# The first expert step's token rows: by selection products instead of a gather

## The diff under test

Ahead of the loop `slot_tokens`, the gather and `turn_rows` go. In their place `select_rows` multiplies the token rows on chip by the selection matrix, 8 column blocks by 3 token blocks, straight into the PSUM banks that `turn_rows` wrote. It stands behind six of the eight `ple_rows` instead of behind four, and ScalarE copies its result ahead of its last two copies of `pw`. Within the loop the gathers stay; their counts are one lower. The third load ahead, and the selection matrix of the second step, now wait for the selection products. The wait for all `pw` copies moves from the start of a step to its down products.

```diff
@@ -50,6 +50,7 @@
 AHEAD = 4
 NWIN = 20
 NWOUT = 8
+PLE_FIRST = 6
 
 MOE_SLOT = [8, 4, 5, 6, 7, 9, 10, 11, 3, 0, 1, 2]
 
@@ -424,6 +425,7 @@
             sp.wait_ge(utok_psum, 3)
             load_ahead(1)
             sp.wait_ge(u_stored, 32)
+            sp.wait_ge(xg_psum, 1)
             load_ahead(2)
             sp.wait_ge(pw_ready, KD)
             for i in range(2):
@@ -598,12 +600,10 @@
                     .then_inc(xgt_loaded, 16)
 
             pool.wait_ge(u_stored, 32)
-            pool.wait_ge(tok_ready, 1)
-            gather_rows()
             pool.wait_ge(routes, 1)
             end = pool.value_load(nsteps[0:1, 1:2], min_val=PAIRS + 1, max_val=PAIRS * MAXQ + 1)
             with pool.Fori(1, end) as step:
-                pool.wait_ge(tok_ready, step + 1)
+                pool.wait_ge(tok_ready, step)
                 pool.wait_ge(xg_psum, step)
                 pool.sem_inc(pool_self, 1)
                 gather_rows()
@@ -817,12 +817,12 @@
                 if j == 2:
                     act.wait_ge(r_dve, 2)
                     a.activation(e2, t1, ACT.Exp).then_inc(r_act, 1)
+                if j == PLE_FIRST:
+                    act.wait_ge(xg_psum, 1)
+                    a.activation(xg.rearrange("p (b c) n -> p b (c n)", b=2), ps[:, 5:7, :], ACT.Copy).then_inc(xg_ready, 1)
                 act.wait_ge(pw_psum, j + 1)
                 a.activation(pw[:, j, :], ps[:, 3 + j % 2, 0:T], ACT.Copy).then_inc(pw_ready, 1)
             load_table(ACT.Silu)
-
-            act.wait_ge(xg_psum, 1)
-            a.activation(xg.rearrange("p (b c) n -> p b (c n)", b=2), ps[:, 5:7, :], ACT.Copy).then_inc(xg_ready, 1)
             act.wait_ge(routes, 1)
             end = act.value_load(nsteps[0:1, 1:2], min_val=PAIRS + 1, max_val=PAIRS * MAXQ + 1)
             steps = act.value_load(nsteps[0:1, 0:1], min_val=PAIRS, max_val=PAIRS * MAXQ)
@@ -1109,23 +1109,27 @@
                 ins.then_inc(xg_psum, 1)
 
 
-            ple_rows(2)
-            ple_rows(3)
+            def select_rows():
+
+                for c in range(KD):
+                    for t, (_, tn) in enumerate(TOK):
+                        ins = mm(ps[:, 5 + c // 4, (c % 4) * P:(c % 4 + 1) * P], utok[0:tn, t, c * P:(c + 1) * P],
+                                 sel[0:tn, t, :], start=(t == 0), stop=(t == 2))
+                ins.then_inc(xg_psum, 1)
+
+            for j in range(2, PLE_FIRST):
+                ple_rows(j)
             pe.wait_ge(utok_ready, 3)
             pe.wait_ge(sel_ready, 1)
-            slot_tokens()
-            for j in range(4, KD):
+            select_rows()
+            for j in range(PLE_FIRST, KD):
                 ple_rows(j)
-            pe.wait_ge(tok_ready, 1)
-            pe.wait_ge(xgt_loaded, 16)
-            turn_rows()
             pe.wait_ge(routes, 1)
             end = pe.value_load(nsteps[0:1, 1:2], min_val=PAIRS + 1, max_val=PAIRS * MAXQ + 1)
             steps = pe.value_load(nsteps[0:1, 0:1], min_val=PAIRS, max_val=PAIRS * MAXQ)
             def expert_step(step, landed, gate_tiles):
 
                 pe.wait_ge(xg_ready, step)
-                pe.wait_ge(pw_ready, KD)
                 pe.wait_ge(selt_ready, step)
 
                 for gu in range(2):
@@ -1160,6 +1164,7 @@
                     ins = tr(ps[:, 2, k * P:(k + 1) * P], hid[:, k * P:(k + 1) * P], ident[:, :])
                 ins.then_inc(hidt_psum, 1)
                 pe.wait_ge(hidt_ready, step)
+                pe.wait_ge(pw_ready, KD)
                 for hf in range(2):
                     for k in range(2):
                         for o in range(2):
@@ -1176,8 +1181,8 @@
                                 elif k == 1 and hf == 1 and e == 1:
                                     ins.then_inc(y_done[0], 1)
 
-                pe.wait_ge(tok_ready, step + 1)
-                pe.wait_ge(xgt_loaded, 16 * step + 16)
+                pe.wait_ge(tok_ready, step)
+                pe.wait_ge(xgt_loaded, 16 * step)
                 turn_rows()
 
                 pe.wait_ge(selt_ready, step + 1)
@@ -1585,7 +1590,6 @@
                 dve.wait_ge(tok_psum, n)
                 v.tensor_copy(slot_tok[:, 0:1], ps[:, 5, 0:1]).then_inc(tok_ready, 1)
 
-            keep_tokens(1)
             dve.wait_ge(r_act, 1)
             link(v.tensor_reduce(gsum, gexp, AX.X, ALU.add))
             dve.wait_ge(r_act, 2)
@@ -1611,11 +1615,11 @@
                 v.tensor_scalar(gs1, gs1, -2.0 * CAP, None, ALU.add)
                 v.tensor_scalar(gs2, gs2, -2.0 * CAP, None, ALU.add).then_inc(sel_steps, 1)
                 dve.wait_ge(sel_steps, step * 3 - 1)
-                dve.wait_ge(tok_psum, step)
+                dve.wait_ge(xg_psum, step)
                 make_sel().then_inc(sel_steps, 1)
                 dve.wait_ge(sel_steps, step * 3)
                 add_sel().then_inc(sel_ready, 1)
-                keep_tokens(step + 1)
+                keep_tokens(step)
                 dve.wait_ge(silu_ready, step)
                 dve.wait_ge(up_done, step)
                 v.tensor_tensor(hid, silu_e, ps[:, 1, :], ALU.mult).then_inc(hid_ready, 1)
```

## The program it belongs to

```python
def hier_moe(u, ...):
    t = u.reshape(-1, shp[-1])
    ...
    combine = jnp.sum(jax.nn.one_hot(eid, N_EXPERTS, dtype=jnp.float32) * wts[..., None], axis=1).astype(u.dtype)
    out = jnp.zeros_like(t)
    for e in range(N_EXPERTS):
        hdn = jax.nn.silu(t @ w_gate_e[e]) * (t @ w_up_e[e])
        out = out + combine[:, e:e + 1] * (hdn @ w_down_e[e])
    return out.reshape(shp)

# afterwards, in the layer:
h = h + (p.astype(h.dtype) @ w_ple) * jax.nn.sigmoid(rmsnorm(h, g_ple) @ w_ple_gate)
```

## The kernel as it stood

| | before |
|---|---|
| time, median of 3 | 606.64 us (606.27 to 607.57) |
| profiled execution, time / span | 605.79 us / 604.1 us |
| TensorE products busy | 543.0 us (90%) |
| VectorE / ScalarE / GpSimd busy | 263.2 / 162.5 / 87.6 us |
| moved by the DMA engines | 164.21 MB, mean 272 GB/s |
| gathers of token rows | 9, median 8.5 us from issue to landing |

### Its profile

The page is one execution under the profiler, slowest core; times in us unless marked ns, Lnnn a source line. Parts: engine busy times, 40 slices in busy tenths (PEclk is TensorE's granted clock), DMA queues, the critical chain, the costliest instruction groups (busy, mean ns, idle before and its releaser), DMA issues.

```text
span 604.1 us, 7591 instructions
## 1 busy us (share of the span) xinstructions
PE 543.0 (90%) x2743; PEld 351.1 (58%) x2743; DVE 263.2 (44%) x783; ACT 162.5 (27%) x381; POOL 87.6 (15%) x104
## 2 busy tenths in 40 slices
PE   5999999998767778999983999999999999999994
PEld 3888888875545656888771343434343434353782
DVE  1799789413477676101262032414040404040553
ACT  3211211131488683222242010101010101010543
POOL 4000156123144540030000000000000000000000
PEclk9999999998879787999997999999999999999997
DMA  8733444379868858595095399999999999999201
GB/s 339 250 139 141 145 162 167 121 52 236 272 212 255 266 206 314 234 344 237 14 391 189 105 414 423 423 420 422 420 422 420 423 420 422 422 419 422 119 0 72
DMA packets 35755, 164.21 MB, mean 272 GB/s; under 512 B 6456, under 2 KB 12936, under 8 KB 19472
## 3 DMA queue, kind: packets, MB, share of 16 engines
q1 hardware_dynamic: 25104, 139.69, 59.3%
q0 software_dynamic: 6080, 21.80, 11.8%
q10 hardware_dynamic: 4544, 2.37, 1.4%
HBM read 153.43 MB, written 8.26 MB: 268 GB/s over the span
## 4 chain that ended last, share of the span: by engine, by line
PE 78%; DVE 8%; DMA 5%; ACT 4%; issue 3%; SPq 2%; POOL 1%; DVEq 0%; POOLq 0%; ACTq 0%
PE ps L1146 19%; PE ps L922 18%; PE ps L1022 10%; PE ps L1171 10%; PE ps L1208 5%; PE ps L1189 4%; DMA ring<-glu 2%; DVE xraw_s L1422 2%; PE ps L1108 2%; PE ps L913 2%; SPq L374 1%; DMA xbc<-u_rows,slot_tok 1%; DMA ring<-bc_rows 1%; PE ps L1102 1%; PE ps L944 1%
## 5 line engine op out<-in xcount | busy, mean ns | idle before, releaser
L922 PE MATMUL ps<-u,ring 128*128 128x264 f32 x640 | 145.0, 389 | 0.0
L922 PEld LDWEIGHTS ps<-u,ring 128*128 128x128 f32 x640 | 122.6, 192 | 21.6 <-issue 0.4
L1146 PE MATMUL ps<-ring,xraw 128*64 128x512 f32 x480 | 108.4, 605 | 1.1 <-ACT xraw L825 1.1
L1146 PEld LDWEIGHTS ps<-ring,xraw 128*64 128x64 f32 x480 | 33.6, 139 | 65.3 <-issue 63.7
L1171 PE MATMUL ps<-ring,xraw 128*64 128x512 f32 x256 | 57.6, 596 | 5.5 <-ACT xraw L834 5.5
L1627 DVE TENSOR_TENSOR h<-h,ps 128x264 f32<-128x264 f32 x64 | 27.5, 429 | 79.5 <-PE ps L1189 78.6
L1022 PE MATMUL ps<-cat,ring 128*128 128x264 f32 x256 | 60.6, 400 | 1.6 <-DVE cat L1472 1.6
L1022 PEld LDWEIGHTS ps<-cat,ring 128*128 128x128 f32 x256 | 50.4, 198 | 11.5 <-issue 2.4
L596 POOL DMA_INDIRECT xbc<-u_rows,slot_tok x9 | 8.5, 948 | 266.7 <-DVE slot_tok L1586 216.9
L1171 PEld LDWEIGHTS ps<-ring,xraw 128*64 128x64 f32 x256 | 17.8, 137 | 40.1 <-issue 32.0
L522 POOL TENSOR_TENSOR glu<-asg 128x256 f32<-128x256 f32 x8 | 21.4, 2671 | 94.1 <-ACT asg L670 94.1
(11 more groups left out here) (281 smaller groups left out, 610.2 us busy)
## 6 DMA issues: line engine op xcount, KB each, us to landing
ring<-in_w_moe SPq DMA_DIRECT2D x92, 1024.0 KB, 14.6
ring<-in_w_in SPq DMA_DIRECT2D x20, 1024.0 KB, 5.2
ring<-in_w_out SPq DMA_DIRECT2D x8, 1024.0 KB, 6.5
ring<-in_state_s POOLq DMA_DIRECT2D x8, 512.0 KB, 9.5
out_h_s_out<-ring POOLq DMA_DIRECT2D x8, 512.0 KB, 6.2
ring<-in_w_pleg SPq DMA_DIRECT2D x4, 1024.0 KB, 22.2
asg<-acs_rows ACTq DMA_DIRECT2D x8, 256.0 KB, 4.3
glu<-bc_rows POOLq DMA_DIRECT2D x4, 512.0 KB, 6.0
```

Source lines behind the costliest of these rows:

```text
L922: ins = mm(ps[:, BANK[n], 0:T], wv[:, k, q * P:(q + 1) * P], u[:, k, :], start=(k == 0), stop=(k == KD - 1))
L1146: ins = mm(ps[e * CAP:(e + 1) * CAP, gu, :], xg[:, 4 * hf + k, e * CAP:(e + 1) * CAP], wk, start=(hf == 0 and k == 0), stop=(hf == 1 and k ...
```

## A guess before measuring

It took the kernel to stand on the gather's chain ahead of the first gate product: 6.6 us from starting that product earlier plus 2.1 us from the full clock, 8.7 us, giving 598.0 us, range 596.0 to 600.0.

## Timing with the edit

Run time went down by 1.2%.

| | before | after |
|---|---|---|
| time, median | 606.50 us (606.27 to 607.57, 4 executions) | 598.93 us (596.46 to 601.92, 4 executions) |
| ratio to before, 95% interval | | 0.9875 (0.983 to 0.9919) |
| profiled execution, time / span | 605.79 / 604.1 us | 596.46 / 594.7 us |
| gathers of token rows | 9 | 8 |

A forecast was written before the change was run, and what follows sets the result against it.

The forecast's parts named there:

- The wait: Ahead of the first expert step: without gather and turning, the first gate product begins near 322.7 us, 6.6 us earlier.
- the price of the 24 selection products: Ahead of the first gate product: priced by columns at an estimated 0.216 us each, 5.2 us for 24, ending at 319.7 us.
- The start and the end of that term: Selection products start at 314.5 us after seven side products; behind them two more side pairs (1.8 us) run to 321.5 us.
- TensorE's reads of the step count: Just ahead of the first gate product: register reads, an estimated 1.2 us not hidden.
- The clock: First 32 gate products: full clock expected since TensorE no longer rests long before them, another 2.1 us gained.
- The way to slower: Selection products at half clock, 0.89 us each, end at 335.9 us, step 9 us late, about 616 us; slower 0.02.
- the sum of 8.7 us: Whole kernel: first gate product 6.6 us earlier plus 2.1 us from the full clock.
- The stream of weights: Steady steps: transfers full at 421 GB/s, but started by tiles step 1 releases, so they move forward and return no gain.
- the token numbers leading to the gather: Ahead of step 1: one chain from its token numbers to a gather landing in 8.49 us, then turning, copying and gates.

## Afterwards

### Why the prediction was right, and where its terms were off

**The main cause.** The prediction said that the kernel would gain by taking the gather out of the chain ahead of the first expert step, 598.0 us after 606.6 us. It was 598.93 us against 606.50 us, ratio 0.9875 (0.983 to 0.9919), and in a second series 601.86 against 608.14 us, ratio 0.9903 (0.9864 to 0.9943). The cause is the wait for that gather and the low clock that came with it. With the gather put back beside the selection products, unused and waited for by none of them, the kernel took 600.25 us; with the same gather waited for, 618.63 us, when the kernel before took 608.14 us. The two kernels differ only in where that landing is waited for. The 18.4 us between them are more than the gain, since in the second the selection products ran at the low clock behind the wait (15.03 instead of 8.24 us); in the kernel before only the short turning of the rows (1.95 us) and part of the gate products did. So these two runs show the cause, and its size here is read from the traces of the two kernels, as follows.

**The wait.** From the start of ScalarE's copies of the token rows, just ahead of the change, to the first gate product it took 24.37 us before and 20.02 us after, and in a second trace 20.03 us: 4.35 us less, where the prediction had 6.6 us. The step that failed is the price of the 24 selection products. It was taken by moving columns from products of 264 columns, 5.2 us; they took 8.24 us, 0.343 us each. A product of these shapes is two records in the profile, and each loads 128 columns of weights; with 64 instead of 128 moving columns they did not become cheaper by half, but took 9.79 us with a clock that fell on the way, and an estimated 7 us (48 records of about 0.145 us) had it stayed full. The Trainium skill, page "TensorE: Matmul & The Clock Gate", section "LDWEIGHTS (loading the stationary operand)", says that the time of a weight load goes by the columns of the weights and not by their rows. The trace agrees: in the kernel after, the weight loads of the selection products took 183 ns with the 8 rows of the sample tokens and 190 ns with 128 rows, so for its loads the third of the products that sums over 8 tokens costs as much as the others. The rows, of the kernel after, are these (count | busy us, mean ns | idle us):

```profile
L1116 PEld LDWEIGHTS ps<-xbc 128*128 128x128 f32 x32 | 4.3, 190 | 0.9
L1116 PEld LDWEIGHTS ps<-xbc 8*128 8x128 f32 x16 | 2.3, 183 | 1.0
```

**The start and the end of that term.** The products were to begin 9.6 us after the copies of the rows (314.5 us in the trace before); they began 9.80 us after. The prediction then added 1.2 us for TensorE's reads of the step count; the first gate product followed the last side product (of `p @ W_ple`) at once (319.91 + 1.98 = 321.89 us), so these reads are hidden, and this gives back 1.2 of the 3.0 us that the products cost more.

**The clock.** The prediction expected 2.1 us back in the first 32 gate products once TensorE did not stand idle ahead of them. They went from 9.17 to 7.02 us, 2.15 us, with the granted clock of 326 to 338.4 us up from 0.70 to 1.00. That this is the idle time's doing was shown on the kernel before: with unused products put into the wait, the granted clock was 1.00 behind the wait, the rows were turned in 0.89 instead of 1.95 us and the gates took 7.09 instead of 9.17 us. The time of that kernel, 606.54 us, ratio 0.9989 (0.9961 to 1.0017), does not show the gain: the added products ran some 3.4 us beyond the gather's landing, so that the turning began 1.06 us later than before, and the rest is less than executions scatter. The step from 34.38 to 27.88 us, copies of the rows to the second 32 gate products, holds both: 4.35 us + 2.15 us = 6.5 us, where the prediction had 8.7 us. The way to slower that it named, selection products at half the clock for 0.89 us each, did not come: without a wait ahead of them they ran at 1.00 in three traces, and at 0.50 in the kernel that waited they took 0.63 us each (15.03 / 24).

**Why the median came so near all the same.** The measured gains of 7.6 and 6.3 us lie on both sides of the 6.5 us. A gain of 6.5 us makes 600.0 us of 606.5 us, the upper end of the predicted range; 598.93 us lies 1.1 us below that, less than executions scatter. The profiled spans differ by 9.4 us, but 3.0 us of these stand ahead of the change, where the code is the same, and did not come again: the copies of the rows began at 304.90 us before, at 301.87 us in the first trace after and at 304.08 us in the second. So the nearness to 598.0 us is in good part chance: the sum of 8.7 us was 2.2 us too large.

**The stream of weights.** The prediction held that the full transfers of the later steps would not give the gain back, as their stream is started by the first step. The stream did start sooner with the step: its first transfer was issued 3.61 us behind the start of the second 32 gate products both before (342.89 - 339.28 us) and after (333.36 - 329.75 us). But at its end TensorE waited for it in both kernels: the last down products took 8.01 us before and 8.76 us after, instead of the usual 7.09 us. From the second 32 gate products to the end it was 264.82 us before, and 264.95 us in one trace after but 266.93 us in the other, where the down products of the seventh step were late as well (7.88 us). So to the end of the kernel 6.4 us of the gain were left in the first and 4.4 us in the second, and whether the stream takes back a part of it as a rule stays open.

**What was read wrongly without harm.** The prediction had the token numbers leading to the gather. They were there 3 us before it. GpSimd's idle time ahead of the gather was ended by the store of the token rows to the DRAM scratch, and the gather was issued 12.69 us after the copies of these rows began. When an execution had the numbers 1.7 us later (11.09 instead of 9.41 us after that start), the gather still came at 12.66 us. What the change took away is the store and the gather, 12.69 + 8.49 = 21.2 us in series from the start of the copies on; with the products on chip it is 9.80 + 8.24 = 18.0 us, and side products cover the copy of the rows behind them. By this, a remedy that had only made the token numbers sooner would have gained nothing; no run tried one.

### What to carry to other kernels

A round trip through DRAM at the seam between two stages cost this kernel its store, its gather and the clock that fell while TensorE waited; a few products from rows that are still on chip were cheaper, even if they do far more arithmetic, and the stream of weights behind them started sooner as well. Price such small products by their count and their weight loads, not by moving columns: here a record took 0.15 us with 1 moving column (0.89 us for 6) and 0.17 us with 128. To judge a change of 1% where executions scatter as much, measure in the trace from a mark just ahead of the change to one just behind it, and then from there to the end, where another limit can take a part back.

### What the runs showed that was not expected

- The clock can fall while TensorE is busy without a pause: in the one execution with 64 moving columns it went from 1.00 to 0.50 some 4 us into the selection products, and with 128 columns it stayed at 1.00 in three traces. That the columns were the reason is not shown by one execution. Once low, it stayed low for all 24 products of 128 columns (15.03 us, at 0.50) in the kernel whose selection products waited for the gather, and there, as in the kernel before, it rose within the first gate products.
- The same gather of 128 rows took 8.49 us from issue to landing before, and 4.6 and 4.8 us in the two kernels that had it put back, with and without a wait for it. In those the third load ahead, issued at 317.33 us in the kernel before, was issued only behind the selection products (at 340.53 us in the kernel that waited), and so were the two after it. With the unused products put into the wait it took 6.3 us; there these two loads came 2.6 us behind the gather's issue instead of 0.9 us. The Trainium skill, page "Trainium Kernel Development and Optimization", section "Key Constraints", says that transfers of all issuing engines run on the same 16 DMA engines and interleave. The durations agree with that, though no run isolated it. If it is so, putting these loads off would have shortened the wait of the kernel before by an estimated 3.7 us (8.49 - 4.8); no run tried that.
- The kernel before ran between 606.27 and 607.57 us in the four executions of the first series and between 603.46 and 611.91 us in the sixteen of the second. The copies of the token rows, ahead of the change, began between 301.87 and 308.28 us in the seven traces.
